# Rotary embedding in an eight-core encoder block: the half swap by transfers instead of a permutation matmul

**Profile.** One profiled execution on the slowest core, in us unless ns is written; L12 is line 12 of the kernel. 1 busy time (PEld: TensorE's weight loads), 2 busy tenths in 40 slices (PEclk: granted clock), 3 DMA queues, 4 the chain that ended last, 5 costly groups with the idle time before them and its releaser, 6 DMA issues.

```text
span 1118.7 us, 20082 instructions; the slowest of 8 cores (1115.8 to 1118.7 us)
## 1 busy us (share of the span) xinstructions
PE 1080.8 (97%) x6896; PEld 587.8 (53%) x6896; DVE 458.6 (41%) x657; ACT 467.8 (42%) x894; POOL 281.7 (25%) x709
## 2 busy tenths in 40 slices
PE   3999999999999999999999999999999999999997
PEld 2857565558755785444444444444444444444443
DVE  4742546643257454443437777211111122222222
ACT  4635466666576566222226888211111111222221
POOL 6624466675365662001000000211111000000000
PEclk9999999999999999999999999999999999999999
DMA  9851211121131306516005541644445210333321
GB/s 238 185 87 20 39 21 20 20 39 21 20 59 19 59 3 96 112 20 94 1 1 193 202 152 57 95 76 76 76 76 81 42 29 1 113 114 113 112 95 57
DMA packets 31778, 82.04 MB, mean 73 GB/s; under 512 B 4000, under 2 KB 4256, under 8 KB 31552
## 3 DMA queue, kind: packets, MB, share of 16 engines
q0 software_dynamic: 18768, 36.31, 20.6%
q1 hardware_dynamic: 12912, 44.44, 12.3%
HBM read 100.27 MB, written 16.78 MB: 105 GB/s over the span
## 4 chain that ended last, share of the span: by engine, by line
PE 84%; ACT 6%; issue 3%; DVE 3%; DMA 2%; POOL 1%; ACTq 0%; SPq 0%; DVEq 0%; POOLq 0%
PE ps L701 48%; PE ps L948 14%; PE ps L769 6%; PE ps L838 3%; PE ps L893 2%; PE ps L899 2%; PE ps L781 2%; ACT arena L1087 2%; DMA arena<-x 2%; PE ps L744 2%; PE ps L862 1%; PE ps L866 1%; DVE arena L1292 1%; PE ps L870 1%; DVE arena L1287 1%
## 5 line engine op out<-in xcount | busy, mean ns | idle before, releaser
L701 PE MATMUL ps<-arena 128*128 128x512 bf16 x2944 | 674.1, 379 | 1.4 <-ACT arena L1014 0.8
L701 PEld LDWEIGHTS ps<-arena 128*128 128x128 bf16 x2944 | 284.5, 98 | 321.2 <-issue 3.9
L1415 POOL TENSOR_SCALAR_AFFINE_SELECT arena<-arena 128x128 bf16<-128x128 bf16 (+2 forms) x576 | 186.7, 359 | 127.7 <-ACT arena L1037 127.0
L948 PE MATMUL ps<-arena 128*128 128x512 bf16 x704 | 152.1, 379 | 0.0
L1318 DVE TENSOR_TENSOR arena<-ps,arena 128x512 bf16<-128x512 f32 x76 | 52.6, 692 | 207.5 <-PE ps L701 206.8
L1137 ACT ACTIVATE arena<-ps 128x512 f32<-128x512 f32 x76 | 45.4, 597 | 212.9 <-PE ps L701 212.9
L1192 DVE TENSOR_TENSOR arena<-ps,arena 128x512 bf16<-128x512 f32 x96 | 66.3, 691 | 145.9 <-PE ps L701 145.3
L1037 ACT ACTIVATE arena<-ps 128x448 bf16<-128x448 f32 (+1 forms) x160 | 91.0, 569 | 71.7 <-PE ps L838 69.3
L948 PEld LDWEIGHTS ps<-arena 128*128 128x128 bf16 x704 | 68.9, 98 | 83.1
L1362 POOL DMA_DIRECT2D arena<-w_fg x22 | 12.2, 554 | 369.3 <-PE ps L701 369.3
L769 PE MATMUL ps<-arena 128*128 128x256 bf16 x768 | 96.4, 279 | 1.2 <-ACT arena L1014 1.2
(11 more groups left out here) (86 smaller groups left out, 828.8 us busy)
## 6 DMA issues: line engine op xcount, KB each, us to landing
arena<-x SPq DMA_DIRECT2D x32, 512.0 KB, 5.9
y<-arena SPq DMA_DIRECT2D x31, 512.0 KB, 2.9
arena<-y SPq DMA_DIRECT2D x16, 512.0 KB, 4.4
arena<-w_qk POOLq DMA_DIRECT2D x24, 256.0 KB, 5.0
arena<-w_fg POOLq DMA_DIRECT2D x22, 256.0 KB, 5.1
arena<-w_fu POOLq DMA_DIRECT2D x22, 256.0 KB, 5.9
arena<-w_fd POOLq DMA_DIRECT2D x11, 512.0 KB, 7.9
arena<-w_gt POOLq DMA_DIRECT2D x16, 256.0 KB, 4.7
```

What stands on the lines that cost most here:

```text
L701: m = e.matmul(where(key), lhsT=lhs, rhs=rhs, start=(c == 0), stop=(c == 7))
L948: m = e.matmul(where(key), lhsT=hid[f][:, i * 128:(i + 1) * 128], rhs=Wd[:, f, HALF[half]], start=(f == 0), stop=(f == NF - 1))
L1415: m = e.affine_select(out=v, in_=v, pattern=pattern, compare_op=ALU.is_ge, fill=nought, base=base, channel_multiplier=slope)
```

**Starting point.**

- time of the profiled execution: 1120.31 us
- its span on the slowest core: 1118.7 us
- TensorE matmul busy: 1080.8 us (97%)
- VectorE, ScalarE, GpSimd busy: 458.6, 467.8, 281.7 us
- TensorE busy, 50 to 100 us: 49.49 of 50 us
- TensorE busy, 100 to 200, 200 to 300, 300 to 400 us: 97.91, 96.45, 97.53 of 100 us each
- VectorE busy, the same three stretches: 48.15, 44.36, 53.38 us
- ScalarE busy, the same three stretches: 59.48, 65.33, 61.93 us
- TensorE, 700 to 900 us (no attention, 128x512 matmuls): 928 matmuls in 200.00 us
- granted TensorE clock, 50 to 900 us: 1.00 of full

**Task.**

```python
def apply_rope(x, cos, sin):
    half = HEAD_DIM // 2
    rot = concatenate([-x[..., half:], x[..., :half]], axis=-1)
    return (x * cos + rot * sin).astype(x.dtype)

h = rms_norm(x, norm_mix_pre)
u_pool, q, k, v, g_pool, g_attn = split(h @ w_in)
q, k = apply_rope(q, cos, sin), apply_rope(k, cos, sin)
o_attn = dilated windowed attention of q, k, v, the 3 groups merged by their softmax denominators
mix = (sigmoid(g_pool) * y_pool + sigmoid(g_attn) * (o_attn @ w_attn_br)) @ w_out
x = x + rms_norm(mix)
x = x + rms_norm((silu(h2 @ w_gate) * (h2 @ w_up)) @ w_down)     # h2 = rms_norm(x)
```

**Change tried.** The permutation matmul and its matrix go. VectorE writes both products to SBUF, bank*sin as bf16 (`ks`) and bank*cos as f32 (`kc`), each in a ring of three. SyncE issues two transfers of 64 rows that swap the halves of `ks` into `ksw`; VectorE adds `kc` and `ksw` into QT, or for keys into one tile KA, from which four transfers of 32 rows spread a unit's keys to its two KT tiles. The rows of the q/k weights are reordered on the host so that the two rotary halves of both heads lie 64 rows apart, and the lower half of the sine table is negated. The bank is free after the cosine product. A unit makes its key blocks first. The buffers take the place of half of the q/k weight ring, which is two units deep now. The plan takes 3.0 us from the cosine product to the sum.

```diff
     def qk_step(self, u, m, tb):
...
-        self.number("qs", (u, m, tb))
-        self.dve.append(("sin", u, m, tb))
-        self.dve.append(("cos", u, m, tb))
+        n = len(self.blocks)
+        self.flush_tag(("add", n - 3))
+        self.blocks.append((u, m, tb))
+        self.number_of[(u, m, tb)] = n
+        self.dve.append(("sin", n))
+        self.dve.append(("cos", n))
+        self.sp.append(("swap", n))
+        if m == 0 and tb == 1:
+            self.sp.append(("keys", u))
...
-        self.turning.append(((u, m, tb), self.charge("dve", 0.70) + 1.0, k))
+        at = self.charge("dve", 0.69) + 3.0 / 0.2155
+        self.free_at[k] = self.charge("dve", 0.69)
+
+        def add():
+            self.dve.append(("add", n))
+            self.added[n] = len(self.added) + 1
+            done = self.charge("dve", 0.8, at) + (4.6 / 0.2155 if m == 1 else 0.0)
+            self.unit_done[u] = max(self.unit_done.get(u, 0.0), done)
+            if n == 95:
+                self.pool += [("w_gt", 2), ("w_gt", 3)]
+
+        self.later(at, add, ("add", n))
+        if m == 0 and tb == 3:
+            self.pool.append(("w_qk", u + 2) if u + 2 < 12 else ("w_gt", u - 10))
...
         def unit(u):
-            return [self.qk_step(u, m, tb) for m in range(2) for tb in range(4)]
+            return [self.qk_step(u, 1 - m, tb) for m in range(2) for tb in range(4)]
...
+        kc = [f32v(O_WR + 2048 + i * 512, 512) for i in range(3)]
+        ks = [bfv(o, 256) for o in (O_WR + 3584, O_WR + 3840, A + 38912)]
+        ksw = [bfv(O_C1 + 1024 + i * 256, 256) for i in range(3)]
+        KA = bfv(O_C1, 1024)
...
-                elif kind == "rot":
-                    _, u, mq, tb = step
-                    e.wait_ge(*taken(("qk", u, mq, tb)))
-                    q = plan.order_of[("qs", (u, mq, tb))] % 3
-                    e.matmul(where(step), lhsT=rotR, rhs=qs[q], start=False, stop=True,
-                             skip_group_check=True).then_inc(full(step)[0], 1)
...
                     if first_of_unit(i):
-                        for s, v in latest([("rot", u, m, tb) for m in range(2) for tb in range(4)]):
-                            e.wait_ge(s, v)
...
+                        e.wait_ge(rope_done, max(plan.added[plan.number_of[(u, 0, tb)]] for tb in range(4)))
+                        e.wait_ge(keys_in, 64 * (u + 1))
...
                     if n >= 3:
...
+                        e.wait_ge(swapped[n % 3], 32 * (n // 3))
+                    e.tensor_tensor(out=ks[n % 3], in0=where(("qk", u, m, tb)), in1=sinT[tb], op=ALU.mult).then_inc(ks_done, 1)
                 elif kind == "cos":
...
-                    e.tensor_tensor(out=where(key), in0=where(key), in1=cosT[tb], op=ALU.mult).then_inc(taken(key)[0], 1)
...
+                    if n >= 3:
+                        e.wait_ge(rope_done, plan.added[n - 3])
+                    e.tensor_tensor(out=kc[n % 3], in0=where(key), in1=cosT[tb], op=ALU.mult).then_inc(taken(key)[0], 1)
+                elif kind == "add":
+                    n = step[1]
+                    u, m, tb = plan.blocks[n]
+                    e.wait_ge(swapped[n % 3], 32 * (n // 3 + 1))
...
+                    if m == 1 and u and tb == 0:
+                        e.wait_ge(keys_in, 64 * u)
+                    to, of = rotated(n)
+                    e.tensor_tensor(out=to, in0=of[0], in1=of[1], op=ALU.add).then_inc(rope_done, 1)
...
+            for kind, at in plan.sp:
+                if kind == "swap":
+                    n = at
+                    e.wait_ge(ks_done, n + 1)
+                    if n >= 3:
+                        e.wait_ge(rope_done, plan.added[n - 3])
+                    for p in (0, 64):
+                        e.dma_start(out=ksw[n % 3][64 - p:128 - p, :], in_=ks[n % 3][p:p + 64, :]).then_inc(swapped[n % 3], 16)
+                elif kind == "keys":
+                    u = at
+                    e.wait_ge(rope_done, max(plan.added[plan.number_of[(u, 1, tb)]] for tb in range(4)))
+                    if u < 4:
+                        e.wait_ge(zero_done, u + 1)
+                    else:
+                        e.wait_ge(*full(("S", unit_end[u - 4])))
+                    for p in range(0, 128, 32):
+                        h = (p // 32) % 2
+                        e.dma_start(out=KT[u % 4][h][p:p + 32, :], in_=KA[p:p + 32, :]).then_inc(keys_in, 16)
```

More of the change, by code:

```diff
@@ L19 @@
 POOL_R = (1, 2, 4, 8)
-ARENA_WORDS = 52900
+ARENA_WORDS = 52992
 _CACHE = {}
@@ L77, in __init__ @@
         self.n_order = defaultdict(int)
+        self.blocks = []
+        self.number_of = {}
+        self.added = {}
         self.start()
@@ L96, in start @@
         self.held = []
-        self.turning = []
         self.banks = [2, 3, 4, 5, 6, 7]
@@ L100, in start @@
         self.n_bank = 0
-        self.n_qs = 0
         self.open_bank = []
@@ L108, in start @@
                        [(4 * (n2 // 2) + 8, 1, n2, self.v_step(1, n2)) for n2 in range(8)] +
-                       [(max(4 * (n % 4) + 9, 17), 2, n, self.qk_step(0, n // 4, n % 4)) for n in range(8)],
+                       [(max(4 * n + 9, 17), 2, n, self.qk_step(0, 1, n)) for n in range(4)] +
+                       [(22, 2, n, self.qk_step(0, 0, n)) for n in range(4)],
                        key=lambda r: r[:3])
@@ L151, in flush_held, with flush_tag @@
             self.held.pop(0)[1]()
[L153 to L165, removed]
+    def flush_tag(self, tag):
+        while any(t[2] == tag for t in self.held):
+            self.flush_held(self.held[0][0])
     def bank(self):
@@ L170, in bank @@
             self.n_bank += 1
-            while any(t[2] == k for t in self.turning):
-                self.flush_turns(1)
-            return k
[L174 to L177, removed]
+            return k
+        k = min((k for k in self.banks if k not in self.open_bank), key=lambda k: self.free_at.get(k, 0.0))
         self.stall(self.free_at.get(k, 0.0))
@@ L192, in run @@
             self.clock += took
-            self.flush_turns()
+            self.flush_held(self.now())
         return True
@@ L271, in grp_step @@
     def grp_step(self, g, tb):
-        if g == 0 and tb == 0:
-            self.flush_turns(1000)
         k = self.bank()
@@ L300, in scores @@
             assert self.run(1.0, lambda: self.pick(i))
-        if any(t[0][0] == u for t in self.turning):
-            self.flush_turns(1000)
+        for n in range(len(self.blocks)):
+            if self.blocks[n][0] == u:
+                self.flush_tag(("add", n))
         self.stall(self.unit_done.get(u, 0.0))
@@ L336, in values @@
             h = jp * 2 + hh
-            while any(t[2] == c for t in self.held):
-                self.flush_held(self.held[0][0])
+            self.flush_tag(("close", c))
             self.act.append(("den", h, c))
@@ L345, in close @@
                 self.charge("dve", 0.69, at)
-            self.later(at + 3.0, close, c)
+            self.later(at + 3.0, close, ("close", c))
     def pick(self, i):
@@ L514, in build_program @@
     c_cs = din("c_cs", (32, 4096))
-    c_pk = din("c_pk", (128, 448))
+    c_pk = din("c_pk", (128, 384))
     c_icnt = din("c_icnt", (1, 64))
@@ L529, in sems @@
             return [sem("%s%d" % (name, i)) for i in range(n)]
+        ks_done = sem("ks_done")
+        swapped = sems("swapped", 3)
+        rope_done = sem("rope_done")
+        keys_in = sem("keys_in")
         filled = sems("filled", 8)
@@ L608, in build_program @@
         hT = bfv(O_HT, 8192).rearrange("p (c t) -> p c t", c=8)
-        smbf = bfv(O_SM, 128)
-        rotR = smbf[:, 0:128]
-        ident = smbf[:, 128:256]
+        ident = bfv(O_SM, 64)
         icnt = f32v(O_SM + 128, 64).rearrange("p (g v t) -> p g v t", g=4, v=2)
@@ L622, in build_program @@
         wgrp = [bfv(o, 64) for o in (O_C1 + 4928, O_C1 + 4992, O_C1 + 5056, O_SM + 192)]
-        qs = [bfv(O_C1 + 1280 + i * 256, 256) for i in range(3)]
+        kc = [f32v(O_WR + 2048 + i * 512, 512) for i in range(3)]
+        ks = [bfv(o, 256) for o in (O_WR + 3584, O_WR + 3840, A + 38912)]
+        ksw = [bfv(O_C1 + 1024 + i * 256, 256) for i in range(3)]
+        KA = bfv(O_C1, 1024)
         den = [f32v(O_C1 + 2048 + i * 512, 512) for i in range(2)]
@@ L710, in gate @@
                     if tb == 0:
-                        e.wait_ge(w_in[s], 16 * (4 + dc // 4))
+                        e.wait_ge(w_in[s], 16 * ((7 if s < 4 else 1) + dc // 4))
                 project(("gate", n), wring[s][:, c, :], hT[:, c, tb * 512:(tb + 1) * 512], c)
@@ L729, in _ @@
                     key = step[:4]
-                    s = (u % 4) * 2 + mq
+                    s = (u % 2) * 2 + mq
                     if c == 0:
@@ L734, in _ @@
                         if tb == 0:
-                            e.wait_ge(w_in[s], 16 * (u // 4 + 1))
-                        if u == 0 and mq == 0:
+                            e.wait_ge(w_in[s], 16 * (u // 2 + 1))
+                        if u == 0 and mq == 1:
```

(79 more changed lines are left out.)

5 lines of the change are left out of this document (removed).

**Effect.** Slower: a run takes 5.1% more time than it did.

The kernel became slower: 1176.98 us (median of 4 runs, 1175.17 to 1178.43) against 1119.45 us before, a ratio of 1.0512 (95% interval 1.0494 to 1.053). The forecast was 1098.5 us, in a range of 1093 to 1108. Some executions, of whatever kernel, come out some per cent longer with the cores of one die at a lower clock; the medians here are of the others.

What follows compares the result with a forecast made beforehand. TensorE, 97 to 99% busy from 50 to 450 us, was taken as the bound. Terms: -20.7 (matmuls) - 4 (idle) - 1 (ScalarE) + 3 (longer chain) + 2 (held-up sums) = -20.7 us, giving 1098.5 us, range 1093 to 1108.

Steps and rivals of the forecast that it cites:

- the gain: In the rotary stretch, 50 to 450 us: matmuls 20.7 us, idle time 4 us, ScalarE 1 us, taken together as 25.7 us.
- 96 matmuls: Permutation matmuls removed from TensorE's queue, at 0.2155 us each: 20.7 us off the end, one for one.
- 5 us of idle time and freed ScalarE: 4 us back of TensorE's 6.0 us idle before 26 permutation matmuls, and perhaps 1 us from ScalarE's dropped PSUM copies.
- a longer way from a unit's last block to its first scores: Chain grows by 3 to 5 us, exposed at the first unit where little other work stands between: 3 us lost.
- it fits unless a weight load shares the engines: Per rotary block: product, swap and sum take 4 to 5 us, against about 6 us for three blocks in the ring.
- sums held up: On VectorE: sums held up behind swaps may cost another 2 us.
- the sums "fit": On VectorE: 96 added sums at 0.69 us, 66 us, raise it from 45% to about 60% busy; no cost counted.
- The other side that was named: Swaps of 6 us or more beside weight loads block VectorE's queue and PSUM banks, 0.4 us per block: 1132 us, chance 0.08.

**Why the prediction was wrong.**

**The main cause.** The kernel went from 1119 to 1177 us because VectorE's in-order queue stood behind sums whose swapped operand had not landed, and TensorE behind VectorE. With the swap transfers left out the kernel took 1127.5 us: the swaps cost 49.5 us. The full sums cost another 27 to 31 us: with swaps left out and sums cut to 8 of 512 columns the kernel took 1096.9 us. Together that is 80.1 us, where the rest of the change, the permutation matmuls above all, gave back 22.6.

**What was right: the gain.** The forecast counted 20.7 us for 96 matmuls at 0.2155 us and 5 us of idle time and freed ScalarE, 25.7 in all, and took off 3 us for a longer way from a unit's last block to its first scores. Without swaps and with short sums, the longer way still in it, the kernel is 22.6 us faster than the 1119.5 us before. By the forecast's own terms that kernel would have taken 1096.6 us, and it took 1096.9. The matmuls' 20.7 us account for nearly all of the gain; the other terms came out right in their sum by luck. TensorE is idle for 9.4 of 440 us, against 10.0 before, so idle time gave back 0.6 us net; the waits that the longer way can have caused are 2.5 us. And 4 of the 5 us rested on a misreading: the 6.0 us of idle time from which they came stand in front of the permutation's weight loads (PEld), which run beside the matmuls; the matmuls themselves waited 0.4 us (count | busy us, mean ns | idle before):

```profile
L744 PE MATMUL ps<-arena 128*128 128x512 bf16 x96 | 36.2, 379 | 0.4 <-DVE ps L1196 0.2
...
L744 PEld LDWEIGHTS ps<-arena 128*128 128x128 bf16 x96 | 9.3, 97 | 11.3 <-issue 6.0
```

**The step that failed first: "it fits unless a weight load shares the engines", priced at 2 us.** The forecast compared a median chain of 4 to 5 us (product, swap, sum) with 6 us for three blocks, and charged 2 us for sums held up. The median was right: a swap landed 2.1 us after its issue. But the exception is built into the program. The same event, the end of a unit, sets off the last swaps, the loads of the next weights (with the ring now two units deep) and the four key transfers. Swaps of the units' last two blocks took 5.0 us in the median to land, and these are the swaps that the next scores wait for. VectorE waited 65.9 us in 27 places, 40.9 us of it for the first swap behind the key transfers, and this term, priced at 2 us, measured about 50 us. Cutting the weight loads to a sixteenth gave 1156.5 us, leaving out the key transfers 1157.6, both 1140.3: the delay comes from both, and not from one of them.

The Trainium skill, page "DMA: Bandwidth & Descriptors", section "Queues, rings and completion order", says that each DMA engine takes turns, packet by packet, between the queues that have work for it. That fits a swap that slows down beside a weight load of another queue; the runs here show the slowing, 1.9 us at best and 8.3 us at worst, and not the turns.

**The second step: the sums "fit", because VectorE would be 60% busy.** Busy share was the wrong test, in two ways. The sum was priced at 0.69 us after a contiguous addition, but it reads its operands permuted: a unit's keys of the first dilation group, which lie straight, took 0.67 to 0.69 us, all others, read with a stride and written in runs of 32 or 128 columns, 1.06 us or more, 99.8 us in all instead of 66. And it holds up GpSimd: a mask that began with a sum took 1.20 us, where no mask before took over 0.436 us. The value products need the masks, and in the kernel without swaps TensorE waited 11.6 us for them, against 2.3 before; the larger part of its waits there, 19.1 us, still ended with VectorE. This term was zero in the sum and measured 27 to 31 us; how it divides between the sums' own time and the masks was not tested.

The Trainium skill, page "GPSIMD Engine Reference", section "Specifications", says that GpSimd's access to SBUF is shared with VectorE and contended by VectorE instructions with two SBUF inputs. The trace agrees: products with one operand in PSUM left every mask within 0.436 us, the sum with two operands in SBUF did not.

**What was not in the sum: the clock.** TensorE ran at 2.4 GHz through the whole stretch before, and the forecast counted only time in which it stands. To each of its twelve gaps of over 2 us belongs a stretch at 1.2 GHz, 65 us in all; over the 440 us the mean was 0.93. Of the 54.9 us by which the span grew, the matmuls explain -20.7, the idle time +56.2, and some 19 us are left for it. In the kernel without swaps, whose longest gap was 4.1 us, the mean was 0.98; with the sums short as well, 1.00.

**The other side that was named.** The prediction did name the way in which it happened, swaps of 6 us or more beside weight loads that block VectorE's queue, and gave it 1132 us and a chance of 0.08. So the mechanism was seen, and its chance and its price were too low. The rows before held a hint: a weight load took 5.0 us to land, and the diff puts these loads at the unit's end. The price was an even 0.4 us per block, without the sums' cost and the clock; in fact eight gaps of 2.3 to 9.9 us in front of scores make up 42 of TensorE's 66 us.

**Still open.** How much of a late swap is SyncE's issue order (four key transfers take 2.5 us to issue) and how much is shared engines was not tried. With light weights and no key transfers 21.1 us of VectorE's wait were left, 17.4 of them for swaps with some weight load in flight beside them; that these loads are the cause is read from the trace and was not tested.

**What to carry to other kernels.**

Price a transfer that stands in an in-order engine's chain by its landing time beside what the same event sets off, not by its median, and look at which consumer waits for exactly those late ones. Taking work from the limiting engine pays only if the engine that takes it over is free at that moment: check who shares its memory access, and what its operands' layout does to its duration. An idle gap on TensorE costs more than its length when the granted clock falls behind it.

**What was not expected of the hardware.**

An addition of two SBUF operands, 128x512, took 0.67 to 0.69 us straight and 1.06 us or more when it read its operands with a stride and wrote in short runs; which of the two costs the time was not separated. A mask of 128x128 on GpSimd took up to 1.37 us beside such an addition, in the kernel without swaps up to 1.67 us, instead of 0.4. And the costs of late swaps and of long sums added within 4 us: 49.5 and 26.9 us from the changed kernel, 76.4 us, against 80.1 us for both.
